# A gate moved from a stage of its own into the attention loop of an eight-core encoder block

## The chip, the cores and the metric

The program runs on eight cores of one Trainium2 chip. Each core handles one of the eight sequences of the batch, so the cores do the same work on different data and never talk to each other. The metric is device microseconds (us) of the slowest core; lower is better.

## The reference, cut to what matters

```python
h = rmsnorm(x, norm_pre)
proj = einsum('bld,de->ble', h, w_in)
z_ssd, xbc, dt_raw, q, k, v, z_sb, gates = split(proj)
...
y_ssd = einsum('ble,ed->bld', y, w_ssd_proj)          # branch A, a scan
o = stick_breaking(q, k, v)                            # branch B, 16 heads of 64
y_sb = einsum('ble,ed->bld', o * silu(z_sb), w_sb_proj)
merged = g_ssd * y_ssd + g_sb * y_sb
out = einsum('bld,de->ble', merged, w_out)
return x + rmsnorm(out, norm_post)
```

A sequence has 2048 tokens, the model 1024 channels. The change concerns one factor, `silu(z_sb)`, where `z_sb` is a 1024 by 1024 projection of `h` and `silu(z) = z / (1 + exp(-z))`.

## The kernel before, in words

The program is written for five engines by hand: a small recorder (`Sched`) keeps one instruction list for each engine, in the order in which the Python code issues them, and adds a semaphore wait wherever an instruction needs the result of another engine, or of its own engine (on all but TensorE). Nothing is reordered afterwards. An instruction that waits therefore holds up everything behind it on its engine.

The stages run one after another, with a `fence` (all engines wait for all) between them: norm and transpose of `x` into `hT`; convolution; the scan; attention; the merge of the two branches; the output projection.

Attention works in four rounds `qt` of four heads each. Round `qt` has 160 tasks, each one 128-key block against 512 queries. In a step of `attention(qt)`, TensorE (PE) issues four matmuls: query times key for the new task (L807, with a mask matmul L811 on the diagonal), two that accumulate the stick-breaking sums for the task two steps back (L837, L841), and weights times values for the task three steps back (L854). ScalarE (ACT) issues three activations: Exp (L814), Exp (L844) and Ln (L820). VectorE (DVE) issues one bf16 addition into `Ssum` (L828). The scores rotate over PSUM banks 0 to 4, the outputs over banks 6 and 7.

Bank 5 belongs to background work. After every third step the main loop takes one unit from a generator. In the rounds 0 to 2 this is `inproj(qt + 1)`: a unit is eight matmuls into bank 5 (`proj_feat`, L384, or `proj_tok`, L390) and the copies that empty it on DVE (L768, L775, L780). It has 33 units; a round of 163 steps has room for 54. Round 3 has no background work. `inproj(0)` is drained on its own ahead of the rounds.

After the fence behind round 3, the queue of GpSimd (POOL), which issues the weight DMAs, sends for the two 1024 by 1024 weights `wA` and `wB` (four pieces) and for two pieces of the `z_sb` weights. Then 32 units (eight feature tiles times four token groups) compute the gate: eight matmuls into bank 0 or 4, a Silu on ACT (L921) and a multiplication into `ogT` on DVE (L924). After that comes the merge loop (L931 on): per iteration eight matmuls each with `wA` (L938), `wB` (L943) and two gate weights (L384), with Sigmoid on ACT and three DVE operations.

Of the kernel before, what the change touches and what calls it, by code (L numbers as in the profile page):

```python
# [16 lines left out]
C_ZSSD, C_XBC, C_DT, C_Q, C_K, C_V, C_ZSB, C_G = 0, 1024, 2560, 2576, 3600, 4624, 5648, 6672  # L17
# [184 lines left out]
def build(dbg=None, upto="all"):  # L202
# [49 lines left out]
    ps = [nc.alloc_psum_tensor("ps%d" % i, [128, 512], F32) for i in range(8)]  # L252
    B_ps = [Buf(excl=True) for _ in range(8)]
# [232 lines left out]
    for cbk in range(12):  # L486
# [12 lines left out]
         r=[B_aneg], w=[B_aneg])  # L499
    for t in range(NT):  # L500
        proj_tok(wz, [B_wz[2]], 1024, 16, t, ps[2][:, t * 16:(t + 1) * 16], 2)
    K.op("dve", lambda e: e.tensor_tensor(out=dts[:, 0, :, :], in0=ps[2][:, 0:NT * 16].rearrange("p (t h) -> p t h", t=NT),
                                          in1=hv[:, 0:16].unsqueeze(1).to_broadcast([128, NT, 16]), op=ALU.add),
         r=[B_ps[2], B_par], w=[B_dts])
    K.op("dve", lambda e: e.tensor_scalar(out=dts[:, 2, :, :], in0=dts[:, 0, :, :], scalar1=-1.0, scalar2=None, op0=ALU.mult),
         r=[B_dts], w=[B_dts])
    K.op("dve", lambda e: e.tensor_tensor(out=dts[:, 1, :, :], in0=dts[:, 0, :, :], in1=dts[:, 2, :, :], op=ALU.min),
         r=[B_dts], w=[B_dts])
    K.op("act", lambda e: e.activation(out=dts[:, 2, :, :], in_=dts[:, 1, :, :], func=AF.Exp, scale=1.0),
         r=[B_dts], w=[B_dts])  # L510
    K.op("act", lambda e: e.activation(out=dts[:, 3, :, :], in_=dts[:, 2, :, :], func=AF.Ln, bias=1.0, scale=1.0),
         r=[B_dts], w=[B_dts])
    K.op("dve", lambda e: e.scalar_tensor_tensor(out=dts[:, 4, :, :].rearrange("p t h -> p (t h)"),
                                                 in0=dts[:, 0, :, :].rearrange("p t h -> p (t h)"), scalar=0.0,
                                                 in1=dts[:, 3, :, :].rearrange("p t h -> p (t h)"),
                                                 op0=ALU.max, op1=ALU.add), r=[B_dts], w=[B_dts])
    K.op("dve", lambda e: e.tensor_tensor(out=dts[:, 5, :, :], in0=dts[:, 4, :, :],
                                          in1=aneg[:, :].unsqueeze(1).to_broadcast([128, NT, 16]), op=ALU.mult),
         r=[B_dts, B_aneg], w=[B_dts])
    for t in range(NT):  # L520
        bank = 3 + t // 8
        for k_, ci in enumerate((CI_LE, CI_GT, CI_ONES)):
# [3 lines left out]
                r=[B_cf, B_dts], w=[B_ps[bank]])  # L526
    for hb_ in range(2):
        K.op("act", lambda e, hb_=hb_: e.activation(
            out=exa[:, hb_ * 8:(hb_ + 1) * 8, :].rearrange("p t k -> p (t k)"), in_=ps[3 + hb_][:, 0:384], func=AF.Exp),
            r=[B_ps[3 + hb_]], w=[B_exa])  # L530
    K.op("dve", lambda e: e.tensor_tensor(out=dts[:, 6, :, :], in0=dts[:, 4, :, :], in1=exa[:, :, 16:32], op=ALU.mult),
         r=[B_dts, B_exa], w=[B_dts])
# [178 lines left out]
    for c in range(NT):  # L711
        gens = [back(c)]
# [14 lines left out]
    ogT = sb("ogT", [128, 8, L], BF16)  # L727
    B_og = [[[Buf() for _ in range(4)] for _ in range(2)] for _ in range(8)]
# [24 lines left out]
    def inproj(qt):  # L753
        par = qt % 2
        if qt == 0:
            wt, bw = pre_w["ip0a"]
            wt2, bw2 = pre_w["ip0b"]
        else:
            wt, bw = load_w([(C_Q + qt * 256, 256), (C_K + qt * 256, 256)])
            wt2, bw2 = load_w([(C_V + qt * 256, 256)])  # L760
        yield
        for j in range(2):
            for g in range(4):
                proj_feat(wt, bw, j * 128, g, 5)
                for a_ in range(2):
                    pr_ = slice(a_ * 64, a_ * 64 + 64)
                    hl_ = 2 * j + a_
                    K.op("dve", lambda e, hl_=hl_, pr_=pr_, g=g: e.tensor_scalar(  # L768
                        out=qz[par][pr_, hl_, g * 512:(g + 1) * 512], in0=ps[5][pr_, :], scalar1=0.125, scalar2=None,
                        op0=ALU.mult), r=[B_ps[5]], w=[B_qz[par][hl_][g]])  # L770
                yield
        for j in range(2):
            for g in range(4):
                proj_feat(wt, bw, 256 + j * 128, g, 5)
                K.op("dve", lambda e, j=j, g=g: e.tensor_copy(out=kT[par][:, j, g * 512:(g + 1) * 512], in_=ps[5][:]),  # L775
                     r=[B_ps[5]], w=[B_k[par][j][g]])
                yield
        for t in range(NT):
            proj_tok(wt2, bw2, 0, 256, t, ps[5][:, 0:256], 5)
            K.op("dve", lambda e, t=t: e.tensor_copy(out=vtok[par][:, t, :], in_=ps[5][:, 0:256]),  # L780
                 r=[B_ps[5]], w=[B_v[par][t]])
            yield

    def attention(qt):
# [78 lines left out]
        for s in range(NTK + LC):  # L863
# [7 lines left out]
                stageC(tasks[s - LC])  # L871
            yield

    def drain_(gen):
        if gen is not None:
            for _ in gen:
                pass

    drain_(inproj(0))
    for qt in range(4):  # L880
        bg = inproj(qt + 1) if qt + 1 < 4 else None
        n_ = 0
        for _ in attention(qt):
            n_ += 1
            if bg is not None and n_ % 3 == 0:
                try:
                    next(bg)
                except StopIteration:
                    bg = None
        drain_(bg)  # L890

    B_og_all = [B_og[hp][a][Q] for hp in range(8) for a in range(2) for Q in range(4)]
    K.fence()
# [14 lines left out]
        K.dma("pool", wA[:, :, hf * 512:(hf + 1) * 512], wssd_v[:, :, hf * 512:(hf + 1) * 512], w=[B_wA[hf]])  # L908
        K.dma("pool", wB[:, :, hf * 512:(hf + 1) * 512], wsb_v[:, :, hf * 512:(hf + 1) * 512], w=[B_wB[hf]])
    mF1 = mark()  # L910
    szt = [sb("szt%d" % i, [128, 512], BF16) for i in range(2)]
    B_szt = [Buf(), Buf()]
    for i2 in range(2):
        wt, bw = load_w([(C_ZSB + i2 * 512, 512)])
        for j in range(4):
            hp = i2 * 4 + j
            for g in range(4):
                k_ = (j * 4 + g) % 2
                bank = 4 * k_
                proj_feat(wt, bw, j * 128, g, bank)  # L920
                K.op("act", lambda e, k_=k_, bank=bank: e.activation(out=szt[k_][:], in_=ps[bank][:], func=AF.Silu),  # L921
                     r=[B_ps[bank]], w=[B_szt[k_]])
                ogb_ = [B_og[hp][0][g], B_og[hp][1][g]]
                K.op("dve", lambda e, k_=k_, hp=hp, g=g: e.tensor_tensor(  # L924
                    out=ogT[:, hp, g * 512:(g + 1) * 512], in0=ogT[:, hp, g * 512:(g + 1) * 512], in1=szt[k_][:], op=ALU.mult),
                    r=ogb_ + [B_szt[k_]], w=ogb_)
    gs = [sb("gs%d" % i, [128, 512]) for i in range(2)]
    B_gs = [Buf(), Buf()]
    tt = [sb("tt%d" % i, [128, 512]) for i in range(2)]
# [1 line left out]
    for d in range(8):  # L931
        wt, bw = load_w([(C_G + d * 128, 128), (C_G + 1024 + d * 128, 128)])
# [118 lines left out]
```

How the kernel before makes its waits and increments, by code:

```python
        def run(n, e):  # L152
            for kind, waits, fn, o in self.prog[n]:
                for d in waits:
                    e.wait_ge(self._semh(d), d.semval)
                if kind == "op":
                    ins = fn(e)
                    if o.signal:
                        ins.then_inc(self.sem[n], 1)
                elif kind == "dma":
                    out, in_, j = fn
                    e.dma_start(out=out, in_=in_).then_inc(self.dsem[j], 16)
```

## Time and profile before

| | us |
|---|---|
| median of 3 runs | 2040.69 (2038.19 to 2096.58) |
| the profiled execution, its own time | 2037.97 |
| its span on the slowest core | 2036.4 |
| cores of that execution | 2026.0 to 2036.4 |

The span runs from the first to the last instruction of a core. The other 1.6 us of the execution lie around it. All eight cores show the same granted TensorE clock, 0.910 to 0.913 on average. Every row further down is from the slowest core.

### The profile page before, as it was taken

What the parts mean: (1) busy time and instruction counts of PE and PEld (TensorE: products, weight loads), DVE (VectorE), ACT (ScalarE), POOL (GpSimd) and SP (SyncE); (2) the same over time, 40 slices, a digit from 0 to 9 for tenths busy, and PEclk for the clock granted to TensorE, in tenths of its full rate; (3) what the DMA queues carried; (4) which work ended last, traced back from release to release, by engine and by line L of the source; (5) the groups of instructions that cost most, each with busy time, mean ns of one, the idle gap of its engine ahead of it and who ended that gap; (6) DMA issues with size and microseconds to landing.
All of it is one profiled execution on the core that took longest, in us unless ns stands there. A gap on an engine that the chain in (4) does not pass through costs nothing.

```text
span 2036.3 us, 28444 instructions; the slowest of 8 cores (2026.0 to 2036.4 us)
## 1 busy us (share of the span) xinstructions
PE 1503.9 (74%) x7452; PEld 720.9 (35%) x7452; DVE 912.6 (45%) x1822; ACT 1209.8 (59%) x2508; POOL 52.2 (3%) x58
## 2 busy tenths in 40 slices
PE   1576367666665688877988788877777549999984
PEld 1333264444442334422343234422222124444431
DVE  4455537888884254433443354433333212232244
ACT  2454414445442078998899988999999713221232
POOL 0000000000002000000000000000000100000000
PEclk9988757777778999999999999999999869999987
DMA  7610020000000112000010000000000272221256
GB/s 190 104 21 1 0 32 1 1 1 1 1 1 1 21 12 22 2 11 1 1 22 11 1 1 1 1 1 1 1 1 1 29 96 21 21 21 15 35 159 186
DMA packets 52185, 53.47 MB, mean 26 GB/s; under 512 B 19648, under 2 KB 45376, under 8 KB 52032
## 3 DMA queue, kind: packets, MB, share of 16 engines
q0 software_dynamic: 43824, 24.38, 10.8%
q1 hardware_dynamic: 8208, 27.27, 4.4%
q8 instruction: 69, 1.13, 0.2%
q14 instruction: 84, 0.69, 0.1%
HBM read 67.64 MB, written 8.39 MB: 37 GB/s over the span
## 4 chain that ended last, share of the span: by engine, by line
PE 43%; ACT 24%; DVE 14%; issue 12%; DMA 7%; ACTq 0%; DVEq 0%; SPq 0%; POOL 0%; POOLq 0%
PE ps L384 15%; ACT et L814 6%; ACT spb L820 6%; ACT wtb L844 6%; PE ps L854 4%; DVE acc L455 4%; PE ps L390 4%; DMA y<-xb 3%; PE ps L583 3%; PE ps L837 3%; PE ps L938 3%; PE ps L943 3%; PE ps L807 2%; PE ps L841 2%; DVE Lmat L564 2%
## 5 line engine op out<-in xcount | busy, mean ns | idle before, releaser
L814 ACT ACTIVATE et<-ps 128x512 f32<-128x512 f32 (+3 forms) x640 | 373.6, 584 | 126.0 <-PE ps L811 99.3
L384 PE MATMUL ps<-hT,wst 128*128 128x512 bf16 x1664 | 395.7, 393 | 64.1 <-DMA wst<-w_in 39.7
L820 ACT ACTIVATE spb<-et 128x512 bf16<-128x512 f32 (+3 forms) x640 | 399.4, 624 | 1.6 <-ACT wtb L844 0.4
L844 ACT ACTIVATE wtb<-ps 128x512 bf16<-128x512 f32 (+3 forms) x640 | 379.5, 593 | 2.9 <-PE ps L841 2.3
L828 DVE TENSOR_TENSOR Ssum<-Ssum,spb 128x512 bf16<-128x512 bf16 (+3 forms) x512 | 193.4, 378 | 415.8 <-ACT spb L820 327.5
L854 PE MATMUL ps<-wtb,vtok 128*128 128x512 bf16 (+3 forms) x640 | 221.2, 346 | 154.7 <-ACT wtb L844 149.3
L384 PEld LDWEIGHTS ps<-hT,wst 128*128 128x128 bf16 x1664 | 165.1, 101 | 268.1 <-issue 97.5
L837 PE MATMUL ps<-spb,cb 128*128 128x512 bf16 (+3 forms) x640 | 221.7, 346 | 10.1 <-ACT spb L820 4.3
L807 PE MATMUL ps<-qz,kT 128*128 128x512 bf16 (+3 forms) x640 | 221.0, 347 | 0.0
L841 PE MATMUL ps<-Ssum,cb 128*128 128x512 bf16 (+3 forms) x576 | 197.5, 343 | 0.0
L854 PEld LDWEIGHTS ps<-wtb,vtok 128*128 128x128 bf16 x640 | 61.6, 96 | 336.9 <-issue 328.4
L949 ACT ACTIVATE gs<-ps,bgate 128x512 f32<-128x512 f32 x64 | 43.9, 687 | 171.5 <-PE ps L384 140.8
L583 PE MATMUL ps<-cf,Lmat 128*128 128x128 f32 x512 | 96.5, 350 | 31.5 <-DVE Lmat L564 31.5
L837 PEld LDWEIGHTS ps<-spb,cb 128*128 128x128 bf16 x640 | 61.7, 96 | 150.8 <-issue 131.6
L952 DVE TENSOR_TENSOR tt<-ps,gs 128x512 f32<-128x512 f32 x64 | 44.2, 692 | 152.5 <-ACT gs L949 152.5
L455 DVE SCALAR_TENSOR_TENSOR acc<-xraw,convw,acc 128x2048 f32<-128x2048 f32 x36 | 84.6, 2351 | 59.6 <-ACT acc L450 57.1
L583 PEld LDWEIGHTS ps<-cf,Lmat 128*128 128x128 f32 x512 | 88.6, 256 | 41.5 <-issue 38.9
L390 PE MATMUL ps<-wz,hT 128*128 128x512 bf16 (+1 forms) x384 | 68.4, 332 | 24.6 <-ACT CT L467 24.6
L587 ACT ACTIVATE dec<-ps 128x512 f32<-128x512 f32 x64 | 36.6, 595 | 80.6 <-PE ps L583 78.4
L609 DVE SCALAR_TENSOR_TENSOR attnT<-dec,dts,msc 128x128 bf16<-128x128 f32 x256 | 72.5, 347 | 24.9 <-ACT dec L587 24.9
L974 PE MATMUL ps<-wA,mergedT 128*128 128x512 bf16 x256 | 61.5, 402 | 18.4 <-DVE fin L998 12.1
L390 PE MATMUL ps<-wst,hT 128*128 128x256 bf16 x512 | 66.2, 272 | 11.1 <-DVE vtok L780 10.2
(111 smaller groups left out, 1610.3 us busy)
## 6 DMA issues: line engine op xcount, KB each, us to landing
xbuf<-x SPq DMA_DIRECT2D x17, 512.0 KB, 3.6
xb<-x SPq DMA_DIRECT2D x16, 512.0 KB, 4.6
y<-xb SPq DMA_DIRECT2D x16, 512.0 KB, 5.3
wst<-w_in POOLq DMA_DIRECT2D x12, 512.0 KB, 9.0
wst<-w_in POOLq DMA_DIRECT2D x5, 1024.0 KB, 23.5
wst<-w_in POOLq DMA_DIRECT2D x16, 256.0 KB, 6.8
wz<-w_in POOLq DMA_DIRECT2D x2, 1024.0 KB, 15.6
wA<-w_ssd_proj POOLq DMA_DIRECT2D x2, 1024.0 KB, 16.4
```

The lines of the kernel that those rows point to most:

```text
L384: K.op("pe", lambda e, c=c: e.matmul(ps[bank][:], lhsT=wt[:, c, coff:coff + 128], rhs=hT[:, c, g * 512:(g + 1) * 512], start=(c == 0), sto ...
L390: K.op("pe", lambda e, c=c: e.matmul(out_ap, lhsT=hT[:, c, t * 128:(t + 1) * 128], rhs=wt[:, c, coff:coff + ncols], start=(c == 0), stop=( ...
L455: K.op("dve", lambda e, tap=tap: e.scalar_tensor_tensor(out=a_[:], in0=xr[:, tap:tap + L], scalar=convw[:, cbk * 4 + tap:cbk * 4 + tap + 1 ...
L583: K.op("pe", lambda e, hh=hh, h=h: e.matmul(ps[bank][:, hh * 128:(hh + 1) * 128], lhsT=Lmat[:, h, :], rhs=CF(CI_LE), start=True, stop=True ...
L807: K.op("pe", lambda e: e.matmul(ps[bA][:, q0:512], lhsT=kT[par][:, j, c * 128:(c + 1) * 128], rhs=qz[par][:, hl, qs:qs + nq], start=True, ...
L814: K.op("act", lambda e: e.activation(out=e_[:, q0:512], in_=ps[bA][:, q0:512], func=AF.Exp), r=[B_ps[bA]], w=[be])
L820: K.op("act", lambda e: e.activation(out=s__[:, q0:512], in_=e_[:, q0:512], func=AF.Ln, bias=1.0, scale=1.0), r=[be], w=[bsp])
L828: K.op("dve", lambda e: e.tensor_tensor(out=Sn[:, q0p:512], in0=So[:, q0p:512], in1=s__[:, q0p:512], op=ALU.add), r=[bSo, bsp], w=[bSn])
L837: K.op("pe", lambda e: e.matmul(ps[bA][:, q0:512], lhsT=CB(CI_NEGGE), rhs=s__[:, q0:512], start=False, stop=(idx == 0), skip_group_check=T ...
L841: K.op("pe", lambda e: e.matmul(ps[bA][:, q0p:512], lhsT=CB(CI_NEGONES), rhs=So[:, q0p:512], start=False, stop=True, skip_group_check=True ...
L844: K.op("act", lambda e: e.activation(out=w_[:, q0:512], in_=ps[bA][:, q0:512], func=AF.Exp), r=[B_ps[bA]], w=[bw_])
L854: K.op("pe", lambda e: e.matmul(ps[bO][:, q0:512], lhsT=vtok[par][:, c, j * 128:(j + 1) * 128], rhs=w_[:, q0:512], start=(idx == 0), stop= ...
```

## The change

The stage of 32 units after attention goes. A generator `gating(qt)` takes its place: one weight load and eight units for the heads of one round. `gating(qt - 1)` is chained behind `inproj(qt + 1)` as background work of round `qt`, for rounds 1 to 3; `gating(3)` is drained after the last round, ahead of the fence. Each unit uses bank 5 and one scratch tile `gtmp`, and computes the gate with Exp on ACT and four operations on DVE where before there were one Silu and one DVE multiplication.

```diff
+    gtmp = sb("gtmp", [128, 512])
+    B_gtmp = Buf()
+
+    def gating(qt):
+        wt, bw = load_w([(C_ZSB + qt * 256, 256)])
+        yield
+        for j in range(2):
+            hp = 2 * qt + j
+            for g in range(4):
+                proj_feat(wt, bw, j * 128, g, 5)
+                K.op("act", lambda e: e.activation(out=gtmp[:], in_=ps[5][:], func=AF.Exp, scale=-1.0), r=[B_ps[5]], w=[B_gtmp])
+                K.op("dve", lambda e: e.tensor_scalar(out=gtmp[:], in0=gtmp[:], scalar1=1.0, scalar2=None, op0=ALU.add),
+                     r=[B_gtmp], w=[B_gtmp])
+                K.op("dve", lambda e: e.reciprocal(out=gtmp[:], in_=gtmp[:]), r=[B_gtmp], w=[B_gtmp])
+                K.op("dve", lambda e: e.tensor_tensor(out=gtmp[:], in0=ps[5][:], in1=gtmp[:], op=ALU.mult),
+                     r=[B_ps[5], B_gtmp], w=[B_gtmp])
+                ogb_ = [B_og[hp][0][g], B_og[hp][1][g]]
+                K.op("dve", lambda e, hp=hp, g=g: e.tensor_tensor(
+                    out=ogT[:, hp, g * 512:(g + 1) * 512], in0=ogT[:, hp, g * 512:(g + 1) * 512], in1=gtmp[:], op=ALU.mult),
+                    r=ogb_ + [B_gtmp], w=ogb_)
+                yield
...
+    def chain_(*gens):
+        for g_ in gens:
+            if g_ is not None:
+                yield from g_
+
     drain_(inproj(0))
     for qt in range(4):
-        bg = inproj(qt + 1) if qt + 1 < 4 else None
+        bg = chain_(inproj(qt + 1) if qt + 1 < 4 else None, gating(qt - 1) if qt >= 1 else None)
...
         drain_(bg)
+    drain_(gating(3))
...
-    szt = [sb("szt%d" % i, [128, 512], BF16) for i in range(2)]
-    B_szt = [Buf(), Buf()]
-    for i2 in range(2):
-        wt, bw = load_w([(C_ZSB + i2 * 512, 512)])
-        for j in range(4):
-            hp = i2 * 4 + j
-            for g in range(4):
-                k_ = (j * 4 + g) % 2
-                bank = 4 * k_
-                proj_feat(wt, bw, j * 128, g, bank)
-                K.op("act", lambda e, k_=k_, bank=bank: e.activation(out=szt[k_][:], in_=ps[bank][:], func=AF.Silu),
-                     r=[B_ps[bank]], w=[B_szt[k_]])
...
```

TensorE before, in the first head of round 3 (`qz` and `kT` are queries and keys, `spb` and `Ssum` the logs and their sums, `wtb` and `vtok` weights and values):

```order
L807 MATMUL ps0<-qz1,kT1 128x512
L837 MATMUL ps3<-spb0,cb 128x512
L841 MATMUL ps3<-Ssum2,cb 128x512
L854 MATMUL ps6<-wtb2,vtok1 128x512
L807 MATMUL ps1<-qz1,kT1 128x512
L837 MATMUL ps4<-spb1,cb 128x512
L841 MATMUL ps4<-Ssum3,cb 128x512
```

The same place now:

```order
L807 MATMUL ps0<-qz1,kT1 128x512
L837 MATMUL ps3<-spb0,cb 128x512
L841 MATMUL ps3<-Ssum2,cb 128x512
L854 MATMUL ps6<-wtb2,vtok1 128x512
L384 MATMUL ps5<-hT,wst1 128x512 x8
L807 MATMUL ps1<-qz1,kT1 128x512
L837 MATMUL ps4<-spb1,cb 128x512
L841 MATMUL ps4<-Ssum3,cb 128x512
```

A unit's eight L384 matmuls stand between two steps, all into bank 5; the next eight, into the same bank, stand three steps further down.

VectorE before, in the same head of round 3:

```order
L828 TENSOR_TENSOR Ssum2<-Ssum1,spb2 128x512
L828 TENSOR_TENSOR Ssum3<-Ssum2,spb0 128x512
L828 TENSOR_TENSOR Ssum0<-Ssum3,spb1 128x512
L828 TENSOR_TENSOR Ssum1<-Ssum0,spb2 128x512
L828 TENSOR_TENSOR Ssum2<-Ssum1,spb0 128x512
```

And now, from one unit's chain of operations to the next:

```order
L828 TENSOR_TENSOR Ssum2<-Ssum1,spb2 128x512
L885 TENSOR_SCALAR gtmp<-gtmp 128x512
L887 RECIPROCAL gtmp<-gtmp 128x512
L888 TENSOR_TENSOR gtmp<-ps5,gtmp 128x512
L891 TENSOR_TENSOR ogT<-ogT,gtmp 128x512
L828 TENSOR_TENSOR Ssum3<-Ssum2,spb0 128x512
L828 TENSOR_TENSOR Ssum0<-Ssum3,spb1 128x512
L828 TENSOR_TENSOR Ssum1<-Ssum0,spb2 128x512
L885 TENSOR_SCALAR gtmp<-gtmp 128x512
```

Before, the `Ssum` additions followed one another there; four operations now stand behind every three of them.

The whole difference on the queue of POOL (`wst` are the two streaming weight buffers):

```order
 L162 DMA wst<-w_in 128x8x256 x3
 L751 MEMSET qz 64x2048 x8
-L162 DMA wst<-w_in 128x8x256 x9
+L162 DMA wst<-w_in 128x8x256 x13
 L162 DMA wA<-w_ssd_proj 128x8x512
 L162 DMA wB<-w_sb_proj 128x8x512
 L162 DMA wA<-w_ssd_proj 128x8x512
 L162 DMA wB<-w_sb_proj 128x8x512
-L162 DMA wst<-w_in 128x8x512 x2
 L162 DMA wst<-w_in 128x8x128 x16
 L162 DMA wA<-w_out 128x8x512 x2
```

The two large pieces of the gate's weights behind `wA` and `wB` became four smaller ones ahead of them.

## Rows read from the trace of the kernel before

**Rows 1.** Stages: us, busy of each engine (instructions), PEclk granted clock, DMA share, GB/s.

```profile
core 7: us, PE busy (x) PEld busy (x) DVE busy (x) ACT busy (x) POOL busy (x), PEclk, DMA share, GB/s
...
720.00:955.00 235.00, 196.34 (x969) 84.79 (x970) 93.70 (x252) 216.32 (x492) 2.62 (x3) 0.99 0.10 10
...
1400.00:1617.00 217.00, 162.44 (x698) 55.74 (x697) 71.60 (x207) 213.21 (x488) 0.00 (x0) 1.00 0.00 1
...
1655.00:1713.00 58.00, 57.79 (x257) 25.72 (x258) 13.19 (x31) 19.82 (x32) 1.76 (x2) 0.96 0.24 26
1713.00:1929.00 216.00, 216.00 (x1003) 97.90 (x1002) 64.03 (x94) 44.49 (x64) 13.11 (x15) 1.00 0.24 23
```

**Rows 2.** Timeline, ScalarE, round 3, one step: start us, duration us, operation.

```profile
1500.56 0.71 ACT L844 ACTIVATE wtb<-ps 128x512 bf16<-128x512 f32 x1
1501.04 0.76 ACT L820 ACTIVATE spb<-et 128x512 bf16<-128x512 f32 x1
1501.56 0.72 ACT L814 ACTIVATE et<-ps 128x512 f32<-128x512 f32 x1
1502.04 0.73 ACT L844 ACTIVATE wtb<-ps 128x512 bf16<-128x512 f32 x1
```

**Rows 3.** Timeline, VectorE, output copies 40 steps apart, rounds 0 and 3.

```profile
785.58 0.68 DVE L858 CAST ogT<-ps 64x512 bf16<-64x512 f32 x1
...
842.72 0.69 DVE L858 CAST ogT<-ps 64x512 bf16<-64x512 f32 x1
...
1512.97 0.69 DVE L858 CAST ogT<-ps 64x512 bf16<-64x512 f32 x1
...
1565.10 0.68 DVE L858 CAST ogT<-ps 64x512 bf16<-64x512 f32 x1
```

**Rows 4.** Timeline across the fence behind round 3.

```profile
1615.29 0.38 PE L854 MATMUL ps<-wtb,vtok 128*128 128x512 bf16 x1 [0.57 <-ACT wtb L844]
...
1617.25 0.87 POOL L162 DMA_DIRECT2D wA<-w_ssd_proj  x1 [523.98 <-DVE ogT L858]
...
1655.21 57.87 PE L384 MATMUL ps<-hT,wst 128*128 128x512 bf16 x256 [39.55 <-DMA wst<-w_in]
1712.92 1.89 PE L938 MATMUL ps<-xs_tok,wA 128*128 128x512 bf16 x8
1714.64 1.89 PE L943 MATMUL ps<-ogT,wB 128*128 128x512 bf16 x8
```

**Rows 5.** Timeline, drained `inproj(0)`, one unit into bank 5.

```profile
671.66 1.89 PE L384 MATMUL ps<-hT,wst 128*128 128x512 bf16 x8 [0.94 <-DVE kT L775]
...
673.65 0.69 DVE L775 CAST kT<-ps 128x512 bf16<-128x512 f32 x1 [2.14 <-PE ps L384]
...
674.49 1.89 PE L384 MATMUL ps<-hT,wst 128*128 128x512 bf16 x8 [0.94 <-DVE kT L775]
```

**Rows 6.** Groups by line and shape: busy us, mean ns of one, idle before it.

```profile
L587 ACT ACTIVATE dec<-ps 128x512 f32<-128x512 f32 x64 | 36.7, 596 | 80.5 <-PE ps L583 77.3 <-PE ps L618 1.7 <-DVE attnT L609 1.4
...
L952 DVE TENSOR_TENSOR tt<-ps,gs 128x512 f32<-128x512 f32 x64 | 44.2, 692 | 152.5 <-ACT gs L949 152.5
```

**Rows 7.** Single lines on VectorE: ns min/median/max, first and last start.

```profile
L314 DVE RECIPROCAL stat<-stat x17: 163/164/165, 9.2 to 66.7; 128x1 f32<-128x1 f32 x17
...
L505 DVE TENSOR_SCALAR dts<-dts x1: 295/295/295, 262.6 to 262.6; 128x256 f32<-128x256 f32 x1
...
L984 DVE TENSOR_TENSOR st<-st x16: 152/154/161, 1946.4 to 2020.9; 128x1 f32<-128x1 f32 x16
```

**Rows 8.** Timeline: a result handed on, from ScalarE to VectorE, and within VectorE.

```profile
1154.23 0.23 DVE L828 TENSOR_TENSOR Ssum<-Ssum,spb 128x128 bf16<-128x128 bf16 x1 [0.87 <-ACT spb L820]
...
1154.56 0.20 DVE L831 COPY Ssum<-spb 128x128 bf16<-128x128 bf16 x1
...
1660.15 0.60 ACT L921 ACTIVATE szt<-ps 128x512 bf16<-128x512 f32 x1
...
1660.85 0.43 DVE L924 TENSOR_TENSOR ogT<-ogT,szt 128x512 bf16<-128x512 bf16 x1 [44.39 <-DMA wst<-w_in]
```

**Rows 9.** Stretches of the scan stage, columns as in rows 1.

```profile
360.00:364.00 4.00, 1.67 (x12) 1.06 (x12) 2.61 (x4) 0.37 (x2) 0.00 (x0) 0.50 0.00 0
364.00:368.00 4.00, 1.46 (x6) 0.74 (x5) 3.73 (x4) 0.86 (x1) 0.00 (x0) 0.50 0.00 0
```

More of the change, by code:

```diff
@@ L910, in build @@
     mF1 = mark()
-    szt = [sb("szt%d" % i, [128, 512], BF16) for i in range(2)]
-    B_szt = [Buf(), Buf()]
-    for i2 in range(2):
-        wt, bw = load_w([(C_ZSB + i2 * 512, 512)])
-        for j in range(4):
-            hp = i2 * 4 + j
-            for g in range(4):
-                k_ = (j * 4 + g) % 2
-                bank = 4 * k_
-                proj_feat(wt, bw, j * 128, g, bank)
-                K.op("act", lambda e, k_=k_, bank=bank: e.activation(out=szt[k_][:], in_=ps[bank][:], func=AF.Silu),
-                     r=[B_ps[bank]], w=[B_szt[k_]])
[L923 to L926, printed above, removed]
     gs = [sb("gs%d" % i, [128, 512]) for i in range(2)]
```

## The prediction

> **What bounds the kernel now.** I read the stages first, then the timeline inside a stage, then single lines. The stages [rows 1] show two regimes. In the rounds of attention ACT is busy nearly all the time (213.21 of 217 us in round 3), DVE a third of it, and PE three quarters by a count that overlaps. Behind the fence the gate stage is pure PE: 57.79 of 58 us busy. So the gate stage is bound by TensorE, the rounds by ScalarE, and the idea of the change would be to put PE's work under ACT's.
>
> Durations overstate ACT, because its instructions overlap: an activation of 128x512 lasts 0.71 to 0.76 us, yet the next starts 0.48 to 0.52 us later, and a step of three takes 1502.04 - 1500.56 = 1.48 us [rows 2]. Diagonal blocks are shorter. Over 40 steps without background work round 3 takes 1565.10 - 1512.97 = 52.13 us, so three steps, the distance of two background units, take 3.91 us [rows 3]. With a unit of `inproj` every three steps round 0 takes 57.14 us for the same 40; that is 5.0 us for 13.3 units, 0.38 us each [rows 3]. A unit which leaves bank 5 quickly is almost free.
>
> **What goes.** The old stage lies between the issue of `wA`, 1617.25, and the first matmul of the merge, 1712.92: 95.7 us [rows 4]. Of these only 57.9 us are matmuls; ahead of them PE waits for the fifth of five equal weight pieces, which lands 1655.2 - 1617.25 = 38.0 us after the first issue [rows 4]. That wait stays in another form. The merge now needs `wA`, `wB` and two small gate pieces, 4.5 of the former 5 pieces ahead of its first full iteration, so I take 0.9 x 38.0 = 34.2 us (bounds: 34 and 38, if the small pieces gain nothing). While it waits, PE can do the `wA` and `wB` matmuls of the first iteration. What is left of it are 16 matmuls: eight take 1714.64 - 1712.92 = 1.72 us [rows 4], so 3.4 us, and 2.5 us more for the start at half clock, which the old stage paid too (57.87 less 32 x 1.72 = 2.8). A full iteration would be 4 x 1.72 = 6.9, so the merge behaves as if begun 34.2 + 3.4 + 2.5 - 6.9 = 33 us after the issue. Gone: 95.7 - 33 = **62.7 us**. The change of ACT's tables costs nothing on either side, since the old one lay in a stage that PE bound.
>
> **What a unit costs now.** The order of PE and DVE shows one fact on which all else hangs: every unit writes bank 5, and the bank is free only when L888, the third DVE operation, has read it. PE waits for that at the head of the next unit, and behind that wait stand all attention matmuls of the next steps; ACT then runs dry, for it has no more than the work of the three steps between two units. So units can't follow faster than one round trip of bank 5:
> - eight matmuls 1.72, and the two hand-overs between PE and another engine: a unit of `inproj` that empties the bank in 0.69 us has a period of 674.49 - 671.66 = 2.83 us, so 2.83 - 1.72 - 0.69 = 0.42 us [rows 5];
> - Exp from PSUM to fp32, 0.60 us, as L587 [rows 6], and 0.10 us to DVE (1660.15 + 0.60 to 1660.85), then 0.10 us between dependent DVE operations, twice (1154.46 to 1154.56) [rows 8];
> - the addition 128x512 in fp32: between 0.30 us (256 elements, [rows 7]) and 0.69; I take 0.42, twice the element part of L505 above the 0.15 of L984;
> - the multiplication with PSUM 0.69 us, as L952 [rows 6];
> - the reciprocal, r.
>
> Sum: 4.15 us + r. The last multiplication (0.69 us) and the three `Ssum` additions lie behind L888, beside the next eight matmuls, and the `Ssum` that PE needs before the next unit was written before the chain; I cost them at nothing, and at up to 0.5 us a unit if they meet a diagonal with its copies.
>
> **The reciprocal.** The trace has it only for one element per lane, 164 ns, against 154 ns for another operation of one element [rows 7]. Those 10 ns are either the price of one element, then 512 cost 5.3 us, or a fixed cost, then 512 cost 0.69 us like L952. The op's own row is the nearest there is. I take 6 ns an element, a little above the middle, because an operation that costs no more than an addition leaves the 10 ns unexplained: r = 0.16 + 512 x 0.006 = **3.3 us**. Both ends stay for the range.
>
> The Trainium skill, page "VectorE: DVE Perf Modes", section "First, the fixed hardware budget", says that the reciprocal divides iteratively with a repeat count of eight. By eight cycles of 0.96 GHz an element I estimate from it r = 4.4 us; that is a rival below. No run here has yet shown it.
>
> **The sum.** A period is 4.15 + 3.3 = 7.45 us where three steps took 3.91: 3.54 us more for each unit that is followed by another.
> - In rounds 1 to 3: 3 x 7 such units, 74.3 us, and three last ones whose chain nobody waits for, which cost ACT's issue slot of 0.48 and the 0.38 of an ordinary unit, 2.6 us. Together **+77 us**. ACT's 24 added Exps are within that, since ACT idles in each period.
> - `gating(3)`, drained, has no attention beside it: eight periods. PE works 1.72 of 7.45 us there. The scan stage shows the granted clock at 0.50, the 1.2 GHz level, with PE busy 1.67 and 1.46 of 4 us and waiting in between [rows 9], so I take half clock for seven of the eight (+1.72 each): 8 x 7.45 + 7 x 1.72 = 71.6, plus 0.6 for the last multiplication past the last L888, less 1.0, as the first unit starts right behind the last attention matmul at 1615.3 and not at the fence. **+71 us**; with full clock 59.
> - The old stage: **-62.7 us**.
>
> Total +85 us: the profiled span 2036.4 becomes 2122, its own time 2037.97 becomes 2123. The median of the runs lies 2.7 us above that execution, so I forecast 2126 us, +4.2%. For r between 2.4 and 3.9 us and either clock in the drain the same sum gives 2088 to 2143.
>
> The weight loads of `gating` cost nothing in this sum: POOL sends for each as soon as the last matmul that reads its buffer is done, and between that and the first unit lie the other units of the round (16 of `inproj` in rounds 1 and 2).
>
> **Rivals.**
> - *The reciprocal runs at one element a cycle* (r = 0.69). For it: the excess of 10 ns may be fixed cost. Against it: that row is all there is of the operation. The period is 4.84 us, 0.93 above 3.91: rounds +22, drain 8 x 4.84 + 0.6 - 1.0 = +38 (+12 at half clock), less 62.7: -2 to +10, some 2044 us with the runs' 2.7. Not slower by 2%. Its best, with only 0.48 us of ACT left per unit, is -13 us. It decides below r = 1.8 us, where the sum of 85 less 29 x 1.5 us reaches 2%.
> - *The reciprocal takes 4.4 us.* For it: it lies inside the bound of 5.3 from the rows. 29 periods of 1.1 us more: 2158 us; at 5.3 us it would be 2184.
> - *TensorE's clock falls inside the rounds too.* There PE now stands about 3 us in each period. For it: the stalled stretches of the scan stage at 0.50 [rows 9]. Against it: round 3 ran at 1.00, the 2.4 GHz level, with PE short of work in each step [rows 1], and a period keeps 4.3 us of matmuls. Every unit's matmuls at half clock add 21 x 1.72 = 36 us: 2162 us. The skill's page "TensorE: Matmul & The Clock Gate", section "HAM oscillation — how this bites in real kernels", describes just this, short bursts between waits which each begin at half clock; rows 9 agree for the scan stage, and no row here shows it in attention.
> - *The gate hides as meant.* For it: PE has room in the rounds, and 20 to 54 of the 54 places for background units were free. Against it: bank 5's round trip is longer than three steps at any r above 0. What remains hidden is already in the first rival.
>
> **How the numbers follow.** Chances: forecast 0.55, fast reciprocal 0.15, slow reciprocal 0.21, clock in the rounds 0.09. The predicted time is that of the first, 2126 us. The range leaves out the fast reciprocal and the upper tails of the two slow cases: 2070 to 2172 us. A measurement of this kernel tells about 2% from no change, that is 2000 and 2081 us. Only the first rival can end inside or below: 0.13 the same, 0.02 faster. Slower by over 2%: 0.85.
>
> **What would show it right or wrong.** In the profile after: L887 with a mean near 3300 ns (at 700 or 4400 a rival holds); L384 matmuls idle for DVE's L888 some 3 us before each unit; ACT idle before L814 behind each unit, in eight places of rounds 1 to 3; units 7.4 us apart in the rounds, 7.4 to 9.2 in the drain, with the clock there near 0.5; and the merge's first full iteration 35 us or so behind the fence. I am wrong if the units in the rounds lie closer than 5 us, or if the matmuls behind them don't wait for bank 5.

## The result and the profile after

The changed kernel takes 2160.4 us (median of 10, 2155.21 to 2252.03), the kernel before beside it 2039.8: a ratio of 1.0591, 95% interval 1.0580 to 1.0603. The profiled execution took 2160.18 us, its span 2158.6, which is 122.2 us more than before. In some executions of any of these kernels the cores of one die show a lower granted clock and the time is longer; comparisons leave these out, and where few are left, single cores are read.

Where the 122 us lie is read from the output copies of attention, L858, sixteen a round. The last one of round 0 and of round 3, before (start and duration in us):

```profile
946.58 0.69 DVE L858 CAST ogT<-ps 64x512 bf16<-64x512 f32 x1 [2.95 <-PE ps L811]
...
1615.77 0.69 DVE L858 CAST ogT<-ps 64x512 bf16<-64x512 f32 x1 [2.96 <-PE ps L854]
```

and after:

```profile
948.28 0.70 DVE L858 CAST ogT<-ps 64x512 bf16<-64x512 f32 x1 [2.95 <-PE ps L811]
...
1728.99 0.70 DVE L858 CAST ogT<-ps 64x512 bf16<-64x512 f32 x1 [2.95 <-PE ps L841]
```

Rounds 1 to 3 took 669.2 us and take 780.7: **+111.5**. Ahead of them 1.7 us are lost; behind them, up to the end of the span, 420.6 became 429.6: **+9.0**.

The page's costliest groups after. L887 is the operation that no row of before showed at this size:

```profile
L384 PE MATMUL ps<-hT,wst 128*128 128x512 bf16 x1627 | 424.5, 412 | 129.7 <-DVE gtmp L888 89.4
...
L887 DVE RECIPROCAL gtmp<-gtmp 128x512 f32<-128x512 f32 x32 | 107.3, 3353 | 3.6 <-DVE gtmp L885 0.5
```

One reciprocal takes 3353 ns. L384 waited 89.4 us in all for L888. The waits of PE in rounds 1 to 3 alone (total us, times, longest) show what stands in attention's way there:

```profile
PE ps L384 <- DVE gtmp L888: 49.0, 21, 3.1
PE ps L841 <- DVE Ssum L831: 10.7, 3, 3.8
```

21 units wait for bank 5, 2.3 us each; and three times, once a round, an attention matmul waits 3.1 to 3.8 us for `Ssum`. The reciprocals on VectorE's timeline, first and last of each round and two in between:

```profile
1104.56 3.35 DVE L887 RECIPROCAL gtmp<-gtmp 128x512 f32<-128x512 f32 x1
...
1122.03 3.35 DVE L887 RECIPROCAL gtmp<-gtmp 128x512 f32<-128x512 f32 x1
...
1129.59 3.35 DVE L887 RECIPROCAL gtmp<-gtmp 128x512 f32<-128x512 f32 x1
...
1162.39 3.35 DVE L887 RECIPROCAL gtmp<-gtmp 128x512 f32<-128x512 f32 x1
...
1368.87 3.35 DVE L887 RECIPROCAL gtmp<-gtmp 128x512 f32<-128x512 f32 x1
...
1429.39 3.35 DVE L887 RECIPROCAL gtmp<-gtmp 128x512 f32<-128x512 f32 x1
...
1489.84 3.35 DVE L887 RECIPROCAL gtmp<-gtmp 128x512 f32<-128x512 f32 x1
...
1549.43 3.35 DVE L887 RECIPROCAL gtmp<-gtmp 128x512 f32<-128x512 f32 x1
```

The shortest distance is 1129.59 - 1122.03 = 7.56 us. The 21 distances sum to 57.8 + 60.5 + 59.6 = 177.9, 8.47 on average. Behind the last unit of round 1, whose reciprocal starts at 1162.39, the timeline shows the other wait:

```profile
1165.85 0.69 DVE L888 TENSOR_TENSOR gtmp<-ps,gtmp 128x512 f32<-128x512 f32 x1
1166.64 0.69 DVE L891 TENSOR_TENSOR ogT<-ogT,gtmp 128x512 bf16<-128x512 bf16 x1
1167.26 0.29 DVE L828 TENSOR_TENSOR Ssum<-Ssum,spb 128x256 bf16<-128x256 bf16 x1
1167.64 0.20 DVE L831 COPY Ssum<-spb 128x128 bf16<-128x128 bf16 x1
...
1167.99 0.48 PE L841 MATMUL ps<-Ssum,cb 128*128 128x384 bf16 x1 [3.80 <-DVE Ssum L831]
```

The `Ssum` addition stood in VectorE's queue behind the whole chain, and PE behind it for 3.80 us. Stretches after, with columns as in [rows 1] (the granted clock is the number in front of the DMA share): units in rounds 1, 2 and 3, round 3 behind its last unit, and the drained `gating(3)`.

```profile
1104.00:1165.00 61.00, 38.95 (x154) 15.37 (x155) 47.88 (x57) 35.02 (x80) 0.88 (x1) 0.89 0.04 5
1345.00:1440.00 95.00, 67.05 (x273) 28.09 (x277) 60.88 (x90) 61.87 (x138) 1.75 (x2) 0.84 0.09 12
1495.00:1570.00 75.00, 52.16 (x187) 19.16 (x189) 50.20 (x69) 46.79 (x101) 0.00 (x0) 0.84 0.00 1
1570.00:1725.00 155.00, 115.83 (x501) 40.58 (x509) 52.35 (x152) 154.94 (x358) 0.00 (x0) 1.00 0.00 1
1725.00:1802.00 77.00, 28.78 (x70) 8.74 (x72) 42.15 (x34) 7.79 (x14) 0.00 (x0) 0.62 0.00 0
```

ACT, busy throughout in [rows 1], is busy for 35.0 of 61 us among the units and for 154.9 of 155 behind them. The clock is at 1.00 without units, 0.84 to 0.89 with them. Finally the rows that answer to [rows 4], from the drain to the second iteration of the merge:

```profile
1736.34 3.57 PE L384 MATMUL ps<-hT,wst 128*128 128x512 bf16 x8 [5.74 <-DVE gtmp L888]
...
1803.01 0.88 POOL L162 DMA_DIRECT2D wA<-w_ssd_proj  x1 [373.95 <-DVE ogT L891]
...
1835.96 5.28 PE L384 MATMUL ps<-hT,wst 128*128 128x512 bf16 x16 [11.72 <-DMA wst<-w_in]
...
1841.07 1.89 PE L950 MATMUL ps<-xs_tok,wA 128*128 128x512 bf16 x8
```

Eight matmuls in the drain take 3.57 us, the 1.2 GHz level, after 5.74 us of waiting. The gate pieces land 32.9 us after the first issue (1835.96 - 1803.01).

### The profile page after: what moved, and what is told of

Same layout as the page of the kernel before. It is cut to its first block, busy times and chain, and to the rows that moved or that the text cites. A ratio compares the mean times of both kernels' runs of the same rounds, so it can differ in the third digit from the quotient of the medians.

```text
span 2158.6 us, 28485 instructions; the slowest of 8 cores (2140.0 to 2158.6 us)
## 1 busy us (share of the span) xinstructions
PE 1527.2 (71%) x7323; PEld 733.8 (34%) x7452; DVE 1062.5 (49%) x1918; ACT 1210.4 (56%) x2507; POOL 54.0 (3%) x60
## 4 chain that ended last, share of the span: by engine, by line
PE 41%; ACT 21%; DVE 20%; issue 11%; DMA 6%; DVEq 0%; ACTq 0%; POOL 0%; SPq 0%; POOLq 0%
PE ps L384 15%; ACT et L814 5%; DVE gtmp L887 5%; ACT spb L820 5%; ACT wtb L844 4%; DVE acc L455 4%; PE ps L390 4%; PE ps L854 4%; DMA y<-xb 3%; PE ps L583 3%; PE ps L950 2%; PE ps L955 2%; PE ps L837 2%; PE ps L807 2%; DVE Lmat L564 2%
## 5 line engine op out<-in xcount | busy, mean ns | idle before, releaser
L384 PE MATMUL ps<-hT,wst 128*128 128x512 bf16 x1627 | 424.5, 412 | 129.7 <-DVE gtmp L888 89.4
L814 ACT ACTIVATE et<-ps 128x512 f32<-128x512 f32 (+3 forms) x640 | 368.0, 575 | 126.0 <-PE ps L811 99.3
L820 ACT ACTIVATE spb<-et 128x512 bf16<-128x512 f32 (+3 forms) x640 | 394.4, 616 | 1.3 <-ACT wtb L844 0.2
L844 ACT ACTIVATE wtb<-ps 128x512 bf16<-128x512 f32 (+3 forms) x640 | 373.9, 584 | 12.3 <-PE ps L841 10.8
L384 PEld LDWEIGHTS ps<-hT,wst 128*128 128x128 bf16 x1664 | 168.1, 104 | 349.5 <-issue 197.4
L841 PE MATMUL ps<-Ssum,cb 128*128 128x512 bf16 (+3 forms) x566 | 197.6, 349 | 13.0 <-DVE Ssum L831 10.7
L455 DVE SCALAR_TENSOR_TENSOR acc<-xraw,convw,acc 128x2048 f32<-128x2048 f32 x36 | 84.6, 2351 | 60.4 <-ACT acc L450 57.9
L887 DVE RECIPROCAL gtmp<-gtmp 128x512 f32<-128x512 f32 x32 | 107.3, 3353 | 3.6 <-DVE gtmp L885 0.5
L884 ACT ACTIVATE gtmp<-ps 128x512 f32<-128x512 f32 x32 | 19.1, 597 | 150.3 <-PE ps L384 138.9
```

What stands on the lines that cost most here:

```text
L455: K.op("dve", lambda e, tap=tap: e.scalar_tensor_tensor(out=a_[:], in0=xr[:, tap:tap + L], scalar=convw[:, cbk * 4 + tap:cbk * 4 + tap + 1 ...
L814: K.op("act", lambda e: e.activation(out=e_[:, q0:512], in_=ps[bA][:, q0:512], func=AF.Exp), r=[B_ps[bA]], w=[be])
L820: K.op("act", lambda e: e.activation(out=s__[:, q0:512], in_=e_[:, q0:512], func=AF.Ln, bias=1.0, scale=1.0), r=[be], w=[bsp])
L841: K.op("pe", lambda e: e.matmul(ps[bA][:, q0p:512], lhsT=CB(CI_NEGONES), rhs=So[:, q0p:512], start=False, stop=True, skip_group_check=True ...
L844: K.op("act", lambda e: e.activation(out=w_[:, q0:512], in_=ps[bA][:, q0:512], func=AF.Exp), r=[B_ps[bA]], w=[bw_])
L887: K.op("dve", lambda e: e.reciprocal(out=gtmp[:], in_=gtmp[:]), r=[B_gtmp], w=[B_gtmp])
```

## The experiments

The theory after the result: (a) the reciprocal makes the period; (b) TensorE's clock falls in the rounds; (c) the units behind which nobody was to wait do hold attention up, through VectorE's queue. Ratios are against the kernel before on the same chip.

**The reciprocal left out of the chain.**

```diff
-                K.op("dve", lambda e: e.reciprocal(out=gtmp[:], in_=gtmp[:]), r=[B_gtmp], w=[B_gtmp])
```

> Leaves out the reciprocal (the gate is z times 1 + exp(-z) instead of z over it). Round-trip theory: the reciprocal, measured at 3.35 us, is the largest term of the bank-5 round trip, so the trip falls from 7.6 to 4.1 us, below the 3.9 + 0.9 us that three steps and a unit's own work need. Units about 4.8 us apart, rounds +22 us instead of +111, granted clock 1.00 in the rounds, no wait for Ssum behind the last unit, drain 8 x 5.9 us; in all 2033 to 2046 us. Rival (ACT's added Exp and PE's added matmuls are what the rounds pay for, the DVE chain lies beside them): only the drain gains, 8 x 3.4 us, 2130 us.

Measured: 2050.8 us, ratio 1.0045 (1.0027 to 1.0063), a little above the theory's range and far from the rival. The last output copies of round 0 and round 3:

```profile
946.57 0.69 DVE L858 CAST ogT<-ps 64x512 bf16<-64x512 f32 x1 [2.96 <-PE ps L811]
...
1644.63 0.70 DVE L858 CAST ogT<-ps 64x512 bf16<-64x512 f32 x1 [2.95 <-PE ps L841]
```

Rounds 1 to 3 take 28.9 us more than before, where the changed kernel has 111.5. So 83 of the 111 us, and most of the loss in all, go with this one instruction: (a) is shown. What the instruction brings along goes with it: the clock among the units is 1.00, and no wait of PE for `Ssum` is longer than 0.3 us. The 28.9 is above the 22 expected: in blocks without a diagonal the units lie 5.47 us apart, and three such steps take 3 x 1.48 = 4.4 us, not the 3.91 of an average over a head.

**TensorE kept busy**: dummy matmuls into bank 4, eight a unit and 24 in the drain, the scores rotating over four banks in place of five.

```diff
-    NAB = 5
+    NAB = 4
...
+                proj_feat(wt, bw, j * 128, g, 4)
+                if qt == 3 and (j or g):
+                    for _ in range(2):
+                        proj_feat(wt, bw, j * 128, g, 4)
```

> Eight matmuls whose result nobody reads go ahead of each unit's eight (24 in the drain), into score bank 4, which attention gives up (four score banks instead of five); they fill the time in which PE waits for bank 5. Theory (the units that are 8 to 9.6 us apart are those whose matmuls ran at the 1.2 GHz level after that wait): granted clock 1.00 in rounds 1 to 3 and in the drain, units 7.6 us apart throughout, rounds +85 to +95 instead of +111, drain 8 x 7.6 instead of 8 x 9.36: 2125 to 2140 us. Rival (the long distances come from diagonal blocks and copies on DVE, and the clock has no part): no gain, 2160 us or more.

Measured: 2142.1 us, ratio 1.0504 (1.0483 to 1.0525), 2 us above the theory's range, and 18 us less than the changed kernel though it does more. Its clock among the units of round 1, and in the drain:

```profile
1100.00:1165.00 65.00, 50.50 (x237) 20.75 (x236) 50.59 (x63) 38.18 (x87) 0.87 (x1) 0.99 0.15 19
1725.00:1800.00 75.00, 49.83 (x218) 20.78 (x215) 39.02 (x31) 4.19 (x7) 6.99 (x8) 0.89 0.22 29
```

The same stretches show 0.89 and 0.63 without the filler. Units in the rounds lie 7.68 us apart on average, 11 of the 21 distances at 7.56 or 7.57, and in the drain 7.68 instead of 9.34. So the clock cost (8.47 - 7.68) x 21 = 16.6 us in the rounds and (9.34 - 7.68) x 7 = 11.6 us in the drain: (b) is shown. The rounds as a whole gain 10 us only and take 101 more than before, where 85 to 95 were expected. The other 6 us are lost ahead of the first unit of each round: there the way from the round before to the first reciprocal is 1.8, 3.1 and 1.5 us longer, probably because the filler stands in front of attention's matmuls there with no wait to fill.

**A unit every sixth step** instead of every third: time enough for bank 5.

```diff
                     r=ogb_ + [B_gtmp], w=ogb_)
                 yield
+                yield
```

> Units of the gate in rounds 1 to 3 are issued every sixth step instead of every third; nothing else changes. Six steps last 7.8 to 8.9 us, longer than the round trip of 7.6, so no unit waits for bank 5 any more. Theory (the Ssum additions behind the four operations on DVE hold PE up by 3 to 4 us, as behind the last unit of each round now): each of the 24 units costs 2.7 to 4.7 us, rounds +65 to +110, and PE waits for Ssum 24 times; 2110 to 2160 us. Rival (bank 5 is all there is): rounds +25, 2070 to 2080 us.

Measured: 2161.2 us, ratio 1.0602 (1.0586 to 1.0618): nothing gained, and 1 us above the theory's range. The waits of PE in its rounds:

```profile
PE ps L841 <- DVE Ssum L828: 30.7, 12, 2.7
PE ps L841 <- DVE Ssum L831: 27.4, 8, 3.6
PE ps L841 <- DVE Ssum L826: 10.7, 4, 3.3
```

No wait for bank 5 is left in the rounds, and each of the 24 units has a wait for `Ssum` in its place, 68.8 us in all, 2.9 each. One of them on the timeline:

```profile
1128.90 0.43 DVE L885 TENSOR_SCALAR gtmp<-gtmp 128x512 f32<-128x512 f32 x1 [0.49 <-ACT gtmp L884]
...
1129.44 3.35 DVE L887 RECIPROCAL gtmp<-gtmp 128x512 f32<-128x512 f32 x1
...
1133.69 0.69 DVE L891 TENSOR_TENSOR ogT<-ogT,gtmp 128x512 bf16<-128x512 bf16 x1
1134.30 0.42 DVE L828 TENSOR_TENSOR Ssum<-Ssum,spb 128x512 bf16<-128x512 bf16 x1
1134.86 0.38 PE L841 MATMUL ps<-Ssum,cb 128*128 128x512 bf16 x1 [2.56 <-DVE Ssum L828]
```

The chain holds VectorE's queue for 1134.30 - 1128.90 = 5.4 us, and attention runs dry before it ends. The rounds take 109.3 us more than before, 4.6 a unit, as with the bank wait (111.5). The 40 us that are not waits for `Ssum` were not taken apart, but the clock has a part in them. In the stretch that begins the units of round 1 it is 0.82 here and 0.89 in the changed kernel:

```profile
1100.00:1165.00 65.00, 46.93 (x188) 19.11 (x187) 39.74 (x63) 45.09 (x103) 0.00 (x0) 0.82 0.08 10
```

That shows (c), and more: bank 5 was one of two waits of similar length (2.3 us a unit in the changed kernel, 2.9 here) that overlapped.

**Bank 5 freed early**: ACT copies z out of the bank, and L888 reads the copy.

```diff
+                K.op("act", lambda e, zt=zt: e.activation(out=zt[:], in_=ps[5][:], func=AF.Copy), r=[B_ps[5]], w=[bz])
...
-                K.op("dve", lambda e: e.tensor_tensor(out=gtmp[:], in0=ps[5][:], in1=gtmp[:], op=ALU.mult),
+                K.op("dve", lambda e, zt=zt: e.tensor_tensor(out=gtmp[:], in0=zt[:], in1=gtmp[:], op=ALU.mult),
```

> ACT also copies z from bank 5 into a bf16 tile, and the multiplication L888 reads that, so the bank is free after two activations and no longer waits for the reciprocal. Theory (bank 5 is the first limit and DVE's own work the next, close behind it): the trip falls to 3.3 us, but DVE still does 5.4 us of gate and 1.5 us of Ssum per unit, so units stand 6.9 to 7.1 us apart where they stood 7.6 to 9.6, and PE waits for Ssum instead of for the bank: rounds +85 to +105 instead of +111, in all 2130 to 2155 us. Rival (only the bank holds the rounds up, DVE has room): units 5.4 us apart, rounds +40, 2075 to 2100 us.

Measured: 2111.5 us, ratio 1.0354 (1.0336 to 1.0371), a miss: between both. Nearly half of the gain of 49 us is the drain's, where units lie 6.27 us apart instead of 9.34 (7 x 3.07 = 21.5 us); the rounds gain 111.5 - 82.6 = 28.9. There they lie 7.06 us apart in blocks without a diagonal, and it is the end of VectorE's chain that they wait for:

```profile
1123.77 0.69 DVE L895 TENSOR_TENSOR ogT<-ogT,gtmp 128x512 bf16<-128x512 bf16 x1
1124.38 0.42 DVE L828 TENSOR_TENSOR Ssum<-Ssum,spb 128x512 bf16<-128x512 bf16 x1
1124.55 0.60 ACT L886 ACTIVATE gtmp<-ps 128x512 f32<-128x512 f32 x1 [1.49 <-DVE ogT L895]
1124.94 0.38 PE L841 MATMUL ps<-Ssum,cb 128*128 128x512 bf16 x1 [1.21 <-DVE Ssum L828]
```

PE waits for `Ssum` behind the chain, and the next Exp waits for `gtmp`, which L895 has only just read. The two waits end together with the chain; this run does not tell which of them would hold the units alone.

**The chain on ACT**: sigmoid as Exp, Ln, Exp, without the addition and the reciprocal.

```diff
-                K.op("dve", lambda e: e.tensor_scalar(out=gtmp[:], in0=gtmp[:], scalar1=1.0, scalar2=None, op0=ALU.add),
...
-                K.op("dve", lambda e: e.reciprocal(out=gtmp[:], in_=gtmp[:]), r=[B_gtmp], w=[B_gtmp])
+                K.op("act", lambda e: e.activation(out=gtmp[:], in_=gtmp[:], func=AF.Ln, bias=1.0, scale=1.0), r=[B_gtmp], w=[B_gtmp])
+                K.op("act", lambda e: e.activation(out=gtmp[:], in_=gtmp[:], func=AF.Exp, scale=-1.0), r=[B_gtmp], w=[B_gtmp])
```

> 1/(1+exp(-z)) as exp(-ln(1+exp(-z))): two more activations on ACT, addition and reciprocal gone from DVE. Round-trip theory: the trip is 1.7 + 0.4 + three activations (0.6 each) + 0.7 + hand-overs 0.5 = 5.2 us; ACT issues 3 x 0.5 us more per unit, so units stand 5.4 to 5.8 us apart: rounds +40, drain 8 x 5.2 to 6.9, in all 2055 to 2075 us. Rival (ACT bounds the rounds, so what is added to ACT costs its full duration of 3 x 0.6 us and the waits between dependent activations on top, while DVE's chain costs nothing): 2150 us or more.

Measured: 2100.7 us, ratio 1.0292 (1.0270 to 1.0314), a miss: between both. One unit on ACT:

```profile
1117.96 0.60 ACT L884 ACTIVATE gtmp<-ps 128x512 f32<-128x512 f32 x1 [1.39 <-PE ps L384]
...
1118.64 0.63 ACT L885 ACTIVATE gtmp<-gtmp 128x512 f32<-128x512 f32 x1
...
1119.37 0.63 ACT L886 ACTIVATE gtmp<-gtmp 128x512 f32<-128x512 f32 x1
1119.90 0.58 ACT L814 ACTIVATE et<-ps 128x512 f32<-128x512 f32 x1
```

An activation that needs the one before it starts 0.68 or 0.73 us after it, where independent ones start 0.48 to 0.52 us apart [rows 2]. With 1.39 us of idleness ahead, this unit takes 3.3 us from attention on the engine that bounds the rounds. They take 71 us more than before, where the theory had 40: it charged three slots of 0.5 us and no idleness.

**Only the drained part changed**: `gating(3)` with Silu and two banks, as the old stage had it; the rounds stay.

```diff
-    drain_(gating(3))
...
+            bank = 4 * k_
+            proj_feat(wt, bw, j * 128, g, bank)
+            K.op("act", lambda e, k_=k_, bank=bank: e.activation(out=szt[k_][:], in_=ps[bank][:], func=AF.Silu),
...
```

> Rounds as in the changed kernel; only the last eight units, behind round 3, are done with Silu, one DVE multiplication and two banks in turn, as the old stage did. Round-trip theory: the drain's 74 us fall to 8 x 1.72 + a table load 1.3 + 2 to 3 us for the end = 17 us, the rounds stay at +111: 2100 to 2106 us. Rival (the drain costs mostly the half clock): -14 us, 2146 us.

Measured: 2104.6 us, ratio 1.0312 (1.0293 to 1.0330), as expected. Of some 73 us that the drain takes in the changed kernel, 56 go with the chain and its single bank.

**The old stage's weights sent early**, in the kernel before, with no unit moved.

```diff
+        if qt == 2:
+            zw = [load_w([(C_ZSB + i2 * 512, 512)]) for i2 in range(2)]
...
-        wt, bw = load_w([(C_ZSB + i2 * 512, 512)])
+        wt, bw = zw[i2]
```

> The kernel before, with one edit: the two pieces of the gate's weights are sent for during round 3, ahead of wA and wB, so that the old stage of 32 units can start right behind the fence. Theory: of the 95.7 us between fence and merge 38 us are a wait for weights that lie behind 4 MB of others; the 55 us of matmuls then run while wA and wB land (34 us), and the merge begins some 57 us behind the fence: 2000 to 2005 us. Rival (the loads of wA and wB set the merge's start, or PE at half clock needs the time anyway): not below 2030 us.

Measured: 1999.9 and 2001.0 us, ratio 0.9805 (0.9784 to 0.9826). The 38 us in front of the 57.9 us of matmuls in [rows 4] were a wait for a transfer, and they go without touching attention.

**The mended change**: the chain in pieces (the reciprocal as four of 128 columns, each with an `Ssum` addition behind it), bank 5 freed early, units seven or nineteen steps apart. First with the drained part left as in the run with bank 5 freed early, then with Silu there too.

```diff
-                K.op("dve", lambda e: e.reciprocal(out=gtmp[:], in_=gtmp[:]), r=[B_gtmp], w=[B_gtmp])
+                for p in range(4):
+                    K.op("dve", lambda e, p=p: e.reciprocal(
+                        out=gt[:, p * 128:(p + 1) * 128], in_=gt[:, p * 128:(p + 1) * 128]), r=[bg_], w=[bg_])
+                    yield
...
-            if bg is not None and n_ % 3 == 0:
+            if bg is not None:
```

> From the kernel with bank 5 freed early (2111.5, whose rounds 1 to 3 take 82.6 us more than before). In the rounds the chain of a unit is cut: the reciprocal in four pieces of 128 columns, and these and the two multiplications each one step apart, with an addition into Ssum between any two; units seven steps apart in rounds 1 and 2, nineteen in round 3. The drained gating(3) stays. Theory (what stalls attention is 5.4 us on end of VectorE's queue ahead of the next Ssum addition): no piece is longer than 0.96 us, so PE no longer waits for Ssum by more than 1 us; what is left of a unit is two slots of ACT, 0.96, and 0.38 of matmuls, so 24 x 1.34 = 32 us in the rounds, up to 55 as VectorE is nearly full in rounds 1 and 2 (8 units of 6 us and 56 additions of 0.42 in 73 us); round 3 is the cheapest. 2061 to 2084 us. Rival (VectorE's time for the chain is added to attention wherever it stands): rounds stay at +75 to +85, 2104 to 2114 us.

Measured: 2070.4 us, in the one execution that is left for comparison; in the profiled one core 3 has a span of 2066.6, and its rounds take 40.0 us more than before. That is inside the theory's range, but from so few runs no interval can be given.

> The same rounds, and gating(3) with Silu on ACT and two banks ahead of the fence, as in the run that changed it alone; there what follows round 3 took 369.2 us, and 407.8 in the kernel with bank 5 freed early, so 38.6 us less than the run with the cut chain. Theory: 2022 to 2045 us; rival: 2066 to 2076 us. The parts add up if the difference of the two is 36 to 41 us. The kernel before has 2040: by the theory the change, so mended, ends about where it began, since what is left hidden of the old stage (95.7 less 33 us) is given back in the rounds and in the eight drained units.

Measured: 2034.8 us, ratio 0.9969 (0.9957 to 0.9981). Its rounds take 42.5 us more than before (13.9, 14.9 and 13.7), 1.8 a unit against 4.65 in the changed kernel, though VectorE is busy slightly longer for a unit (5.3 us, 5.2 there). That round 3 would be the cheapest hardly shows: nineteen steps between units cost nearly what seven do. Behind round 3 lie 373.1 us, in the run above 409.8: 36.7 less, as expected. VectorE in round 1:

```profile
1117.67 0.95 DVE L893 RECIPROCAL gtmp<-gtmp 128x128 f32<-128x128 f32 x1
1118.54 0.36 DVE L828 TENSOR_TENSOR Ssum<-Ssum,spb 128x512 bf16<-128x512 bf16 x1
1118.82 0.94 DVE L893 RECIPROCAL gtmp<-gtmp 128x128 f32<-128x128 f32 x1
1119.79 0.42 DVE L828 TENSOR_TENSOR Ssum<-Ssum,spb 128x512 bf16<-128x512 bf16 x1
```

and PE's waits for `Ssum` in its rounds, the longest 1.1 us:

```profile
PE ps L841 <- DVE Ssum L831: 3.7, 9, 0.7
...
PE ps L841 <- DVE Ssum L826: 1.1, 1, 1.1
```

The clock goes up with it, to 0.97 in the stretch that shows 0.82 with units six steps apart:

```profile
1100.00:1165.00 65.00, 50.87 (x228) 19.51 (x226) 43.02 (x92) 60.54 (x138) 0.00 (x0) 0.97 0.07 9
```

So it is the unbroken 5.4 us in front of `Ssum` that cost, by the waits and the lower clock that they bring, not VectorE's time. The run changes three things at once, but bank 5 freed alone leaves the rounds at +82.6 and six steps between units alone at +109.3; these two together without the cut were not run. The kernel is level with the one before.

**A version that beats both**: the old stage with its weights sent early; 12 of its 32 projections run in round 3, where no background work was, copied to bf16; behind the fence Silu and product follow beside the other 20, while `wA` and `wB` arrive.

```diff
+        for j in range(3):
+            for g in range(4):
+                proj_feat(wt, bw, j * 128, g, 5)
+                K.op("dve", lambda e, j=j, g=g: e.tensor_copy(out=qz[0][:, j, g * 512:(g + 1) * 512], in_=ps[5][:]),
+                     r=[B_ps[5]], w=[B_qz[0][j][g]])
+                yield
...
-        bg = inproj(qt + 1) if qt + 1 < 4 else None
+        bg = inproj(qt + 1) if qt + 1 < 4 else zstore()
```

> On top of the kernel with early gate weights: twelve of the 32 gate projections run in round 3 as background units which only copy z as bf16 into the query buffer of the other parity, idle in that round; Silu and multiplication of these twelve, and the other twenty units, run behind the fence while wA and wB land. Theory: a unit that leaves bank 5 after 0.69 us costs 0.4 us in the round, 12 x 0.4 = 5 us; behind the fence 20 x 1.72 = 34 us remain, as long as the weights take, so the merge begins some 36 us behind it instead of 57: 1982 to 1990 us. Rival (units in round 3 cost as much as outside, 1.7 us each, since PE has no free time there): 2000 us, no gain.

Measured: 1989.7 us, ratio 0.9754 (0.9738 to 0.9771). Across the fence:

```profile
1633.76 34.69 PE L384 MATMUL ps<-hT,wst 128*128 128x512 bf16 x160 [1.06 <-DVE ogT L858]
1668.29 1.89 PE L958 MATMUL ps<-xs_tok,wA 128*128 128x512 bf16 x8
```

The merge's first matmul starts 34.5 us after the stage's, without a wait for a weight; in [rows 4] it started 57.7 us after the stage's and 95.7 after the issue of `wA`. The twelve units were not as cheap as expected: round 3 takes 222.6 us instead of 211.0, so 0.97 us each and not 0.4. The gain of the run lies behind the fence.

## Why the prediction was right, and where not

The direction is as forecast, and the time is inside what was said: 2160 against 2126, range to 2172. The mechanism, a chain through bank 5 that the reciprocal makes long, is borne out. That the time is still in the range is in part luck: the range's upper part stood for a slower reciprocal or a lower clock in the rounds, and what fills it is about half the second of these, and for much of the rest a wait that no rival had. By its own steps:

- **The reciprocal**: 3.3 forecast, 3.35 measured; the 10 ns of excess at one element were the price of an element and not a fixed cost, with 6.2 ns for each in the end. (The addition was 0.43 us; the working given for it yields 0.44, and 0.42 was taken.) The fast rival falls with that, and so does the slow one, although its time (2158) lies nearest to the result. The repeat count of eight that the Trainium skill states for the reciprocal ("VectorE: DVE Perf Modes", section "First, the fixed hardware budget"), taken as eight cycles an element, gave the estimate of 4.4 us; these rows show 3.353, and the measurement decides.
- **The period**: 7.45 forecast, 7.56 at full clock. With 3.91 us for the three steps [rows 3] that each of the 21 distances holds, 82.1 in all, the rounds' extra at full clock is 21 x 7.57 - 82.1 = 76.9, forecast 74.3.
- **The clock in the rounds**, sized at nothing and given 9% as a rival: the distances beyond 7.57 us add up to 177.9 - 21 x 7.57 = 18.9 us, and 16.6 of them are gone with the filler. The units' stretches show 0.84 to 0.89, and the filler brings 0.99. The full price of the rival, 36, is not reached, since some units keep the 2.4 GHz level: the eight matmuls last 1.89 us in nine of the 24, and up to 3.57 in the others. The Trainium skill's page "TensorE: Matmul & The Clock Gate", section "HAM oscillation — how this bites in real kernels", describes such bursts between waits, there for a DMA; these rows agree, now in attention and with waits for VectorE.
- **"Three last ones whose chain nobody waits for", 2.6 us**, is the step that failed: what is left of the rounds' 111.5 is 111.5 - 177.9 + 82.1 = 15.7, and 10.7 of it are the three waits of L841; the rest was not taken apart. With it failed "the three `Ssum` additions lie behind L888 ... I cost them at nothing": they stand behind the whole chain in VectorE's queue, and attention needs them two steps on. In a row of units the wait for bank 5 covered this one, which is why the sum came out near by the bank alone. Units six steps apart, by the bank's reckoning nearly free, cost as much.
- **The drain and the old stage**: +71 - 62.7 = +8.3 forecast, +9.0 measured. Units lie 9.34 us apart on average (9.17), and the merge behaves as if begun 1841.07 - 6.9 - 1803.01 = 31.2 us after the issue (33); so the drain side is 73.5.

The rounds were thus 34.6 us too cheap: 18.9 in the longer distances, nearly all of it the clock, 13.1 behind the last units, mostly the wait for `Ssum`, and 2.6 for the period.

## What to carry to other kernels

Before an operation is put between others as background, ask for each engine that works in order how long it holds the queue without a break, and what of the main chain stands behind it; while that stays, freeing a buffer (here 28.9 of the 111.5 us in the rounds) or spreading the units (2.2 us) brings only a part or nothing. An operation that the trace has only at one element per lane should be bounded by a price per element. Where a stage looks like work to be hidden, look first whether part of it is a wait for a transfer: here that was 38 us, to be had by an earlier issue.

## What the runs showed of the hardware

- The reciprocal on VectorE goes by the element: 164 ns for one column [rows 7], 947 ns for 128, 3353 for 512, so 6.2 ns each.
- On ACT a 128x512 activation that reads the result of the one before starts 0.68 to 0.73 us after it; independent ones 0.48 to 0.52 [rows 2].
- With 368 matmuls more (eight for each of 32 units, sixteen more for seven) the kernel was 18 us faster; the granted clock rose from 0.89 to 0.99 and from 0.63 to 0.89 in the two stretches shown.
